# When the mLSTM masks may start, and where the output transposes stand, in a two-layer hybrid mixer

**Trace summary.** The page is one execution under the profiler, slowest core; times in us unless marked ns, Lnnn a source line. Parts: engine busy times, 40 slices in busy tenths (PEclk is TensorE's granted clock), DMA queues, the critical chain, the costliest instruction groups (busy, mean ns, idle before and its releaser), DMA issues.

```text
span 2543.5 us, 44412 instructions; the slowest of 8 cores (2519.1 to 2543.5 us)
## 1 busy us (share of the span) xinstructions
PE 2037.3 (80%) x15198; PEld 1197.7 (47%) x15198; DVE 1100.0 (43%) x1864; ACT 1101.0 (43%) x2148; POOL 465.1 (18%) x521
## 2 busy tenths in 40 slices
PE   4257598876755999999998779977773699999996
PEld 3133255543423556666654345554341366665543
DVE  5244365445554422432431466644555442352342
ACT  1355376655553312522520377765554430341231
POOL 0111123445441000000001001344544000000000
PEclk8578699887856999999999799988885899999998
DMA  8999889754133222432442964542413222234352
GB/s 201 226 141 113 102 93 105 104 84 71 32 94 104 83 84 83 150 133 83 142 115 74 133 90 51 74 80 42 73 44 110 91 100 84 83 128 138 105 177 83
DMA packets 201481, 261.15 MB, mean 103 GB/s; under 512 B 68080, under 2 KB 158768, under 8 KB 188976
## 3 DMA queue, kind: packets, MB, share of 16 engines
q0 software_dynamic: 155312, 87.25, 28.3%
q1 hardware_dynamic: 36592, 143.79, 17.2%
q10 hardware_dynamic: 9360, 27.26, 2.9%
HBM read 299.91 MB, written 70.25 MB: 146 GB/s over the span
## 4 chain that ended last, share of the span: by engine, by line
PE 66%; issue 8%; ACT 8%; DVE 6%; POOL 5%; DMA 4%; another core or an unknown queue 1%; DVEq 0%; ACTq 0%; POOLq 0%; SPq 0%
PE psum L533 42%; PE psum L933 18%; ACT BUF L1403 2%; DMA AW<-ada_w 1%; ACT GRS L1403 1%; DMA LXS<-xc 1%; PE psum L724 1%; POOL LE L1943 1%; DMA ST<-x 1%; DVE MT L950 1%; POOL LE L1949 1%; ACT H L1403 1%; PE psum L732 1%; DVE GPL L961 1%
## 5 line engine op out<-in xcount | busy, mean ns | idle before, releaser
L533 PE MATMUL psum<-H,RING 128*128 128x384 bf16 (+2 forms) x2816 | 481.4, 334 | 21.8 <-ACT H L1403 21.8
L533 PEld LDWEIGHTS psum<-H,RING 128*128 128x128 bf16 x2816 | 277.4, 99 | 221.2 <-issue 29.3
L933 PE MATMUL psum<-A1Y,RING 128*128 128x384 bf16 (+2 forms) x2112 | 359.3, 331 | 6.2 <-DVE XT L958 6.2
L1403 ACT ACTIVATE TM<-psum 128x384 f32<-128x384 f32 (+2 forms) x352 | 175.5, 500 | 299.9 <-PE psum L533 165.9
L958 DVE SCALAR_TENSOR_TENSOR XT<-psum,MOD,XT 128x384 f32<-128x384 f32 (+2 forms) x176 | 104.3, 626 | 463.9 <-PE psum L933 403.4
L933 PEld LDWEIGHTS psum<-A1Y,RING 128*128 128x128 bf16 x2112 | 206.2, 98 | 156.7 <-issue 11.5
L950 DVE TENSOR_TENSOR A1Y<-TM 128x384 bf16<-128x384 f32 (+2 forms) x264 | 149.5, 570 | 191.4 <-ACT TM L1403 191.1
L950 DVE TENSOR_TENSOR GSC<-psum,CB 128x1024 bf16<-128x1024 f32 x108 | 131.5, 1218 | 100.6 <-PE psum L704 63.5
L1403 ACT ACTIVATE H<-XT 128x384 bf16<-128x384 f32 (+2 forms) x88 | 42.4, 525 | 268.8 <-DVE XT L958 268.8
L533 PE MATMUL psum<-BUF,WO 128*128 128x384 bf16 (+2 forms) x704 | 122.9, 337 | 12.7 <-DVE BUF L958 12.7
L933 PE MATMUL psum<-A1X,RING 128*128 128x384 bf16 (+2 forms) x704 | 121.7, 331 | 0.0
(11 more groups left out here) (226 smaller groups left out, 3405.4 us busy)
## 6 DMA issues: line engine op xcount, KB each, us to landing
RING<-w1s SPq DMA_DIRECT2D x48, 1024.0 KB, 4.9
RING<-w2s SPq DMA_DIRECT2D x48, 1024.0 KB, 5.0
w1s<-mlp_w POOLq DMA_DIRECT2D x16, 1024.0 KB, 60.6
w2s<-mlp_w POOLq DMA_DIRECT2D x16, 1024.0 KB, 14.1
XT<-xs ACTq DMA_DIRECT2D x5, 3072.0 KB, 13.8
AW<-ada_w POOLq DMA_DIRECT2D x12, 1024.0 KB, 28.2
AH<-ada_w POOLq DMA_DIRECT2D x24, 512.0 KB, 11.0
xs<-XT ACTq DMA_DIRECT2D x3, 3072.0 KB, 13.2
```

Of the source, the lines that this page charges most:

```text
L533: inst = e.matmul(out, lhsT=lhsT, rhs=rhs, start=(i == 0), stop=(i == len(pairs) - 1))
L933: inst = e.matmul(ps(b * 512, n), lhsT=v3(RING[i % NR], 256)[:, f % 16, kt * 128:(kt + 1) * 128], rhs=a1t(l, f, t0 - p0, n), start=(f == 0 ...
L1403: return e.activation(out=out, in_=in_, func=func, **kw)
```

**Timings so far.**

| what | value |
|---|---|
| time, median of 3 runs | 2545.88 us (2543.07 to 2794.55) |
| the profiled execution: its time, its span | 2545.11 us, 2543.5 us (core 6, the slowest) |
| spans of the 8 cores | 2519.1 to 2543.5 us |
| busy on core 6: PE, DVE, ACT, POOL | 80%, 43%, 43%, 18% |
| granted TensorE clock of core 6 (mean) | 0.883 |
| PE busy in 580 to 680, 680 to 745, 745 to 790 us (layer 0, mLSTM) | 70.8, 39.1, 16.7 us |
| PE busy in 1770 to 1880, 1880 to 1930, 1930 to 1975 us (layer 1, mLSTM) | 80.1, 27.7, 18.9 us |
| granted TensorE clock in those six stretches | 0.84, 0.66, 0.50; 0.84, 0.67, 0.50 |

**Task.**

```python
def mlstm_chunked(q, k, v, i_pre, log_f, state):
    ...
    w = jnp.einsum('bnlhd,bnshd->bnhls', q, k) * jnp.exp(log_d - m_row[..., None])   # log_d: causal mask
    e_in = jnp.exp(g - m_row)
    num = jnp.einsum('bnhls,bnshe->bnlhe', w, v) + jnp.einsum('bnhl,bnlhd,bnhde->bnlhe', e_in, q, C_prev)
    den = jnp.sum(w, axis=-1) + e_in * jnp.einsum('bnlhd,bnhd->bnhl', q, n_prev)
    den = jnp.maximum(jnp.abs(den), jnp.exp(-m_row))
    h = num / jnp.moveaxis(den, 2, 3)[..., None]
...
yc.append(o.reshape(Bsz, T, C_WIDTH))                # one for each direction d
...
y = head_rmsnorm(jnp.concatenate([ya[0] + ya[1], yb[0] + yb[1], yc[0] + yc[1]], axis=-1), head_norm_g) * gate
```

**Modification.** The key projection goes ahead of `turned_out` in TensorE's order. From item 16 on, a mask waits for the output products ('om') of the item ahead and no longer for its transposes ('o'). ScalarE does the RG-LRU's powers and the copy of the projected keys ahead of the square of the turned outputs.

```diff
@@ tensor_program
                 if nt:
                     scored(on, 0)
+                if 0 <= n - 1 < NF:
+                    projected('k', n - 1, (v_at, 'kd', l, n - 1) if is_gla(n - 1) else (a_at, 'kc', l, n - 1))
                 if 0 <= on - 1 < NF and not is_gla(on - 1):
                     turned_out(on - 1)
-                if 0 <= n - 1 < NF:
-                    projected('k', n - 1, (v_at, 'kd', l, n - 1) if is_gla(n - 1) else (a_at, 'kc', l, n - 1))
                 if nt:
                     po(on, 0)
@@ vector_program
             def masked(n, p):
                 e.wait_ge(*pe_at.at('sc', l, n, p))
-                if n > 0:
+                if n > 15:
+                    e.wait_ge(*pe_at.at('om', l, n - 1, min(p, len(tiles_of((n - 1) % 5)) // 2 - 1)))
+                elif n > 0:
                     e.wait_ge(*out_done(l, n - 1))
@@ scalar_program
+                if 0 <= lk < NK:
+                    lru_powers(lk)
+                if 0 <= n - 1 < NF and not is_gla(n - 1):
+                    channels(n - 1, 'k')
                 if 0 <= on - 1 < NF and not is_gla(on - 1):
                     squared(on - 1)
-                if 0 <= lk < NK:
-                    lru_powers(lk)
                 if 0 <= lk - 2 < NK and unit_of(lk - 2)[1] == 1:
                     lru_factors(lk - 2)
                 if 0 <= on - 1 < NF:
                     factored(on - 1)
                 if 0 <= n - 2 < NF:
                     key_copy(n - 2)
                 if n < 15:
                     exponentials(n)
-                if 0 <= n - 1 < NF and not is_gla(n - 1):
-                    channels(n - 1, 'k')
```

**Predicted.** The prediction took the kernel as bound by TensorE's own order, which keeps running into other engines. Its terms, 10 + 7 = 17 us off 2545.9, gave 2529 us, range 2512 to 2547.

**After the run.** The kernel needs nearly the same time, 0.39% less.

The kernel takes 2534.19 us (median of 5 runs, 2529.37 to 2537.36). The ratio to the kernel before is 0.9961, with a 95% interval of 0.9945 to 0.9977: 9.9 us faster, between 5.9 and 14. That is within 2%, clear of the noise, and inside the forecast range of 2512 to 2547 us. Some runs, such as that of 2794.55 us before, are several per cent longer; the ratios here leave them out.

A forecast was written before the change was run, and what follows sets the result against it.

The forecast's parts named there:

- the first term: Masks no longer waiting for the transposes of the chunk ahead, in 15 mLSTM steps of each layer: 10 us off.
- much of the mask's wait is off the path: Of VectorE's 30.7 us lost to the transposes in 12 places, a third, 10 us, was put on the path.
- the reorder's term: Bank swap lets the query projection start earlier, up to 2 us in seven steps of a layer; a quarter counted, 7 us.
- GpSimd and the RG-LRU chain: Said to hold many of the steps with the bank swap, so only a quarter of its 28 us was counted.
- The two terms: 10 us from the mask's new wait plus 7 us from the key projection's move and bank swap: 17 us off.
- The slow case: Square behind projection and key copy delays head norm and RG-LRU chain 1 us in 16 steps: 2562 us; over 2% slower 0.02.

**Why the forecast of the time held, and one of its steps did not.**

The forecast was 2529 us, 17 us off, as 10 us from the mask's new wait and 7 us from the reorder with its swap of banks. Measured were 9.9 us (5.9 to 14). The time lies in the range, which also held the time of the kernel before (2545.9 us), so the hit alone proves little. The sum held one term that did not show: that the gain is so near to the 10 us of the first term alone is partly luck, as that term was worth 5.3 us when tried by itself.

The main cause of the gain is the mask's new wait: it no longer waits for the output transposes of the chunk ahead. Alone it made the kernel 5.3 us faster (ratio 0.9979, 0.9968 to 0.9990); the whole change with only this wait put back was 9.4 us slower than before (1.0037, 1.0021 to 1.0053). So it is worth 5.3 us in the old order and 19 us in the new, and without it the change is a loss. The 10 us forecast for it, read from the old order, are about twice what it gave there. The other 4.6 us of the gain no run pins to one part of the change.

- The reading that much of the mask's wait is off the path was right. VectorE lost 30.7 us to the transposes on core 6, and taking this wait away alone gave 5.3 us of time. In that kernel the masks waited 25.6 us for their own scores instead, against 6.3 before, so that their idle time fell only from 100.6 to 91.8 us. (The forecast counts 15 steps of a layer, of some 20 us each; the new wait acts in 14, from item 16 on, which took 17.1 us on average before.) In steps where the backward RG-LRU writes out, the mask stands behind that output, and the last two steps of each layer take 31.8 or 31.9 us, with either wait.
- The step that failed is the reorder's term: up to 2 us in seven steps of each layer, of which "I count a quarter, 7 us". The waits it was read from did vanish (12.0 us ahead of the turned keys, 7.3 us for the key copy, between 530 and 790 us). But a kernel with the mask's wait and the powers moved, and without the reorder, was as fast as the whole change within the noise (0.9957, 0.9924 to 0.9990, against 0.9961). The gain was given back later in the same step: TensorE's wait for ScalarE's copy of the queries grew from 9.8 to 22.6 us in that stretch, and over the whole kernel it was 34 to 38 us in the four kernels without the reorder and 67 to 71 us in the three with it that leave the query copy in its place. Between that kernel and the whole change, which differ by the reorder alone, 44.1 us of TensorE's waits went and 41.8 us came (core 6, whole kernel). ScalarE could not copy, as the RG-LRU's logarithm stood ahead in its program and waited for GpSimd.
- That this was the place is shown by moving the query copy ahead of the logarithm, on top of the change: 2493.2 us, 0.9788 of before (0.9765 to 0.9812), 44 us more than the change gave. The forecast put this down to "GpSimd and the RG-LRU chain"; it is the chain, but through one copy queued behind it, and with the copy moved the chain allowed 44 us more. Not all of this is waiting: on core 6 TensorE's waits fell by 28.2 us, and its busy time with the same products by 17.4 us, at a mean granted clock of 0.888 against 0.880.
- The two terms were added as if they did not touch each other. They do: the reorder puts a projection of 1.89 us ahead of the transposes, and a mask that still waits for them starts that much later. In the kernel with the old wait the masks' idle time rose from 101.7 to 123.0 us on core 0 and from 100.6 to 115.0 on core 6, and items 21 to 24 of a layer took 52.3 us instead of 47.1.
- The forecast left out that ScalarE's powers move as well. Alone they make no difference that can be measured (0.9988, 0.9971 to 1.0006). In the new order they are needed in front: with the powers behind the key copy and the square the kernel took 1.0063 of before (1.0041 to 1.0085), 26 us more than the whole change, and on that kernel's slowest core ScalarE idled 31.3 us ahead of the key copy instead of 10.6 between 530 and 790 us. About half of that core's loss, 16.6 of 33.7 us, is longer busy time of TensorE at a lower granted clock (0.873 against 0.882).
- The slow case that the forecast named (the square, moved behind the projection and the copy, delays the head norm) did not outweigh the rest. A small delay can be seen: TensorE's sum for the norm waits 11.9 us for the square in the whole kernel after, and 0.9 before. But it comes in the main from the powers ahead of the square, not from the projection and the key copy that the forecast named: it is 8.6 us with the powers moved alone, and 0.9 us with the projection and the copy ahead and the powers behind.

The Trainium skill, "Perfetto Trace Analysis", section "Tensor Engine Instruction (MATMUL, LD_WEIGHTS)", says that ScalarE, VectorE and GpSimd take their instructions strictly first in, first out. The trace agrees: the query projection was over at 640.4 us, and the copy ran at 642.77, right behind the logarithm that had waited 2.41 us.

What stays open: the share of the reorder by itself in time, which the intervals bound only to some 9 us either way, though the waits say that it is small. The key projection's move was not tried without that of the key copy: as the transposed keys now take the bank that the key copy frees, the two would wait for each other in the old order of ScalarE. That is argued from the program, not run. Nor was the query copy moved on the kernel before, so how much of its 44 us needs the change is not known.

**What to carry to other kernels.**

When a wait is taken off an engine, follow the same step on to the next instruction that waits for another engine, and ask what stands ahead of its releaser in that engine's program: the wait may only have moved there. In an order fixed by hand, try the copies that free PSUM banks ahead of instructions that wait for a third engine; one such swap gave 44 us here, against 9.9 us for the whole change. Size such a swap over the whole kernel, not over one stretch. Parts of a reordering should be timed apart and together, since one wait was worth 5.3 us in one order and 19 us in the other.

**What the runs showed of the hardware that was not expected.**

In two kernels TensorE's clock moved together with its waits. With the query copy moved, the same products kept TensorE busy 17.4 us less on core 6 (2016.1 to 1998.7) and 9.3 us less on core 5, at mean granted clocks of 0.888 against 0.880 and 0.887 against 0.882. With the powers behind the square core 5 was busy 16.6 us longer at 0.873 against 0.882. So a change of order can gain or lose by the clock beside what it gains or loses in waits.

The whole change did not gain by it. On core 6 the granted clock between 660 and 680 us was 0.96 before and 0.76 after, and in 640 to 660 us 0.98 and 0.87: such means lie between the two levels of 2.4 and 1.2 GHz. A value projection of 32 products took 1.95 us before, and in the kernel after its counterpart took 3.29 us from 645.02 us and 3.60 us from 660.41 us. Ahead of it TensorE had stood idle for 2.42 and 2.66 us for the query copy, where it had been 0.96 and 1.21 us before. The mean over the whole kernel hardly moved (0.883 before, 0.880 after), and no run here separates what these places cost or shows that the idle time caused them.

```profile
640.00:660.00 20.00, 16.34 (x176) 10.22 (x175) 10.80 (x19) 13.54 (x28) 7.54 (x9) 0.98 0.14 39
660.00:680.00 20.00, 13.61 (x133) 7.46 (x130) 12.41 (x22) 11.44 (x22) 9.71 (x14) 0.96 0.10 36
```

These are the two stretches before, in the view of stretches (busy us and instructions of PE, PEld, DVE, ACT and POOL, then the clock, the DMA share, GB/s), and these after:

```profile
640.00:660.00 20.00, 13.89 (x131) 8.95 (x133) 10.16 (x17) 12.15 (x26) 8.03 (x11) 0.87 0.09 28
660.00:680.00 20.00, 14.46 (x136) 10.18 (x136) 9.53 (x19) 10.90 (x23) 8.72 (x10) 0.76 0.06 21
```
